# Sixteen cache copies on ScalarE's queue in place of eight on the sync engine's, and the output weights subtracted in half rows

**Profile.** The page is one execution under the profiler, slowest core; times in us unless marked ns, Lnnn a source line. Parts: engine busy times, 40 slices in busy tenths (PEclk is TensorE's granted clock), DMA queues, the critical chain, the costliest instruction groups (busy, mean ns, idle before and its releaser), DMA issues. The chain is left out here.

```text
span 988.6 us, 16307 instructions
## 1 busy us (share of the span) xinstructions
PE 879.1 (89%) x5526; PEld 782.1 (79%) x5526; DVE 579.6 (59%) x1171; ACT 463.5 (47%) x901; POOL 325.3 (33%) x271
## 2 busy tenths in 40 slices
PE   4999769999895999979799999979876799999995
PEld 3988669999785999968699998868765688888874
DVE  5657566775785667586667757866688312332222
ACT  6436444545664554465565436646466313222322
POOL 3336254221644412154443314544016211222111
PEclk9999979999997999999899999989895799999999
DMA  8132112022122112212212131120273435455301
GB/s 255 45 102 84 66 30 60 29 66 81 58 78 66 50 39 66 73 59 82 72 30 59 36 97 59 73 85 9 65 243 109 135 96 167 148 156 171 113 24 43
DMA packets 111959, 83.44 MB, mean 84 GB/s; under 512 B 7618, under 2 KB 106178, under 8 KB 111746
## 3 DMA queue, kind: packets, MB, share of 16 engines
q1 hardware_dynamic: 110722, 78.17, 25.5%
q10 hardware_dynamic: 1152, 4.19, 1.3%
HBM read 65.30 MB, written 25.43 MB: 92 GB/s over the span
## 5 line engine op out<-in xcount | busy, mean ns | idle before, releaser
L698 PE MATMUL proj_bank<-h_hi,w_hi 128*128 128x384 f32 (+1 forms) x768 | 279.3, 364 | 0.0
L700 PE MATMUL proj_bank<-h_hi,w_lo 128*128 128x384 f32 (+1 forms) x768 | 254.7, 332 | 0.0
L699 PE MATMUL proj_bank<-h_lo,w_hi 128*128 128x384 f32 (+1 forms) x768 | 254.1, 331 | 0.0
L1392 DVE TENSOR_TENSOR split<-sc_bank,split 128x512 fp32r<-128x512 f32 (+1 forms) x160 | 101.4, 634 | 117.6 <-ACT split L1078 116.8
L698 PEld LDWEIGHTS proj_bank<-h_hi,w_hi 128*128 128x128 f32 x768 | 147.8, 192 | 19.0 <-issue 15.7
L1656 POOL TENSOR_TENSOR work<-work 128x896 f32<-128x896 f32 (+7 forms) x64 | 95.9, 1503 | 165.8 <-DVE work L1438 165.8
L699 PEld LDWEIGHTS proj_bank<-h_lo,w_hi 128*128 128x128 f32 x768 | 148.1, 193 | 1.9 <-issue 1.9
L1078 ACT ACTIVATE split<-sc_bank 128x512 fp32r<-128x512 f32 (+1 forms) x160 | 87.8, 550 | 129.6 <-PE sc_bank L801 122.6
L700 PEld LDWEIGHTS proj_bank<-h_hi,w_lo 128*128 128x128 f32 x768 | 146.8, 191 | 0.0
L801 PE MATMUL sc_bank<-consts,work 128*128 128x128 f32 x576 | 95.2, 286 | 45.9 <-ACT work L1099 39.4
L801 PEld LDWEIGHTS sc_bank<-consts,work 128*128 128x128 f32 x576 | 73.9, 147 | 56.2 <-ACT work L1099 40.8
(11 more groups left out here) (153 smaller groups left out, 1486.6 us busy)
## 6 DMA issues: line engine op xcount, KB each, us to landing
w_raw<-in_w_in_dram SPq DMA_DIRECT2D x64, 256.0 KB, 2.9
out_dram<-stage SPq DMA_DIRECT2D x32, 192.0 KB
work<-in_x_prompt_dram SPq DMA_DIRECT2D x8, 512.0 KB, 8.4
tables<-in_c_prompt_table_dram ACTq DMA_DIRECT2D x8, 512.0 KB, 4.1
kc<-in_cache_k_sb_dram SPq DMA_DIRECT2D x64, 64.0 KB, 1.9
vc<-in_cache_v_sb_dram SPq DMA_DIRECT2D x64, 64.0 KB, 1.9
wo_raw<-in_w_out_dram SPq DMA_DIRECT2D x8, 512.0 KB, 7.1
kc<-in_cache_k_dil_dram SPq DMA_DIRECT2D x32, 128.0 KB, 2.4
```

The lines of the kernel that those rows point to most:

```text
L698: mm(o, w_hi[s][:, k, :], h_hi[:, k, c0:c0 + n_all], start=(k == 0), stop=False)
L699: mm(o, w_hi[s][:, k, :], h_lo[:, k, c0:c0 + n_all], start=False, stop=False)
L700: last = mm(o, w_lo[s][:, k, :], h_hi[:, k, c0:c0 + n_all], start=False, stop=(k == NK - 1))
L1392: ve.tensor_tensor(a_lo[:, k % 2, 0:n], turn_bank(name, ("T", k))[:, 0:n], a_hi[:, k % 2, 0:n].bitcast(F32), ALU.subtract).then_inc(low_se ...
```

**Timings so far.**

- median of 2 runs: 989.28 us (988.58 to 989.98)
- the profiled execution: 990.4 us, of it 988.6 us span from the first to the last instruction
- busy: PE: 879.1 us (89%)
- DVE, ACT, POOL: 579.6 us (59%), 463.5 us (47%), 325.3 us (33%)
- mean clock granted to PE: 0.948 of full
- DMA packets: 83.44 MB; SP's queue 78.17 MB, ACT's 4.19 MB

**Reference program.**

```python
def prompt_layer(x, ...):                     # 1024 new tokens, one sequence
    h = rmsnorm(x, pre_w)
    q_sb, k_sb, v_sb, g_sb, q_dl, k_dl, v_dl, g_dl = in_projection(h, w_in)
    o_sb = stick_breaking_prompt(q_sb, k_sb, v_sb, sb_b)          # 8 heads of 64
    res = [dilated_prompt(q_dl, k_dl, v_dl, slopes, w, r) for (w, r) in DILATIONS]
    o_dl = combine_by_denominator(...)                            # 8 heads of 64
    m = mix_out(o_sb, g_sb, o_dl, g_dl, sb_w, dl_w, w_out)        # gates, norms, then @ w_out
    return x + rmsnorm(m, post_w), k_sb, v_sb, k_dl, v_dl

def sample_layer(x, k_pool, v_pool, k_win, v_win, page_table, ...):   # 8 sequences, 8 new tokens each
    ...
    k_ext = jnp.concatenate([k_win, k_dl], axis=1)                # 256 cached rows, then 8 new ones
    v_ext = jnp.concatenate([v_win, v_dl], axis=1)
    ...
    return x + rmsnorm(m, post_w), k_sb, v_sb, k_ext, v_ext
```

**Change tried.**

`copy_windows` goes from SP's list. In ACT's list a `copy_window` issues one sequence's keys or values, 512 KB, at the slots 12 and 32 of every phase: keys at 12, values at 32, sequence 2i in the `sb` phase of pair i and 2i + 1 in its `dl` phase. SP waits at the very end for sixteen transfers in place of eight. POOL subtracts each 128 x 1024 piece of the output weights in two instructions of 512 columns; the semaphore is set by the second.

```diff
-            def copy_windows(i):
-                for kv in range(2):
-                    sp.dma_start(win_out[kv][bass.ds(2 * i, 2), 0:win, :], win_rows[kv][bass.ds(2 * i, 2)]).then_inc(rows_out, 16)
...
             def body(i, last):
-                copy_windows(i)
                 projection_traffic(2 * i + 1, 1, i, None if last else (0, i + 1))
...
-            sp.wait_ge(rows_out, 16 * 8)
+            sp.wait_ge(rows_out, 16 * 16)
...
+            def copy_window(i, b, kv):
+                src = win_rows[kv][bass.ds(2 * i + b, 1)]
+                act.dma_start(win_out[kv][bass.ds(2 * i + b, 1), 0:win, :], src).then_inc(rows_out, 16)
...
+                    if first == 0 and s in (12, 32):
+                        copy_window(i, 0 if kind == "sb" else 1, 0 if s == 12 else 1)
...
-                gp.tensor_tensor(wo_lo[:, e, :], wo_raw[:, e, :], wo_hi[:, e, :].bitcast(F32), ALU.subtract)\
-                    .then_inc(wo_set, 1)
+                for cols in (slice(0, 512), slice(512, D)):
+                    ins = gp.tensor_tensor(wo_lo[:, e, cols], wo_raw[:, e, cols], wo_hi[:, e, cols].bitcast(F32), ALU.subtract)
+                ins.then_inc(wo_set, 1)
```

**Predicted.** PE, busy for 89% of the span, was taken to bound the kernel. Terms of -29.3 - 6 - 5.6 + 1 = -39.9 us took 990.4 to 950.5, less 1.1 for the median, forecast as 949 us, range 932 to 968.

**Outcome.** Run time went down by 3.4%.

| | before | after |
|---|---|---|
| median | 989.28 us | 955.56 us (955.46 to 955.66, 2 runs) |
| ratio, 95% interval | | 0.966 (0.962 to 0.970) |
| span of the profiled execution | 988.6 us | 953.7 us |
| mean clock granted to PE | 0.948 | 0.965 |

A forecast was written before the change was run, and what follows sets the result against it.

The forecast's parts named there:

- Term A: PE's four long waits in the sb phases: weights land on time, gain 29.3 us, lower bound 26.87, outer bound 37.65.
- POOL's four waits: POOL's waits for late weights, one per sb phase, 10.91, 7.25, 2.67 and 6.04 us, claimed to go: 26.87 us.
- if all that follows keeps its distance: Behind POOL's waits in the sb phases: PE's waits shrink by just 26.87 us, to 10.8 us.
- the four places: PE's waits of 14.08, 10.41, 6.08 and 7.08 us, one per sb phase, expected to fall to 1 to 3 us.
- Term B: PE at 0.50 clock after its four long waits: 6 us gained, 3 at least, 7.8 at most.
- Full clock behind them: Expected sign in the profile after: PE at full clock behind its four waits in the sb phases.
- Term C: Output weights in phase 8: DVE waits half as long for POOL's subtraction, gain 5.6 us, bounds 0 and 11.2.
- The rival by which the second half always comes first: Output weights: POOL's second half always starts before DVE, so the halves don't help: 955 us, 19%.
- Terms D and E: ACT's sixteen copy issues cost 1 us, bounds 0 and 10; copies delaying loads from their new place cost 0, 4.1 at most.
- Rival (1): Copies still hold back loads from their new place, the waits stay, only the output weights' gain remains: 985 us, 8%.
- Rival (2): ACT stands in each of sixteen issues until its copy has left the queue, 4.1 us each: 1014 us, 3%.
- Rival (4): In the sb phases PE's four waits (37.65 us) and the low clock (7.8 us) go wholly: 939 us, 20%.

The follow-up runs named there:

- splits_later: The changed kernel with POOL's weight splits after a key projection moved back in its list, five and seven slots behind their rows' end, not one and two: 945.28 us.
- no_copies: The changed kernel with its sixteen cache copies left out: 956.28 us, ratio 0.965.
- the quarters: Output weights subtracted in pieces of 256 columns, not 512: 955.46 us on the changed kernel, 940.55 us with the weights' splits also moved back.
- four engines: The kernel before, with each 2 MB of copies as one transfer of four sequences at the same place on SP's queue: 963.33 us.
- queue_only: The kernel before, its copies in their old shape issued by ACT at slot 0 of the sb phases, not by SP: 1036.62 us.
- copies_only: The changed kernel with the output weights subtracted in pieces of 1024 columns again: 962.25 us, ratio 0.972.

**Why the prediction was right, point by point.**

The forecast of 949 us was 6.6 us too low and inside its range; the direction and the chain from the copies to PE are as it says. The sum by its terms, in the profiled executions:

**Term A**, -29.3 forecast, measured 37.65 - 11.84 = -25.8. The mechanism is as forecast: POOL's four waits are gone. This is the mis-sized term, and the step of it that failed is "if all that follows keeps its distance". Two distances changed, in opposite directions. The one from the first `difference` to PE's start, which the prediction expected to shrink by 1.6 us in phases 1, 3 and 5, shrank by 1.2 in each: in phase 1 from 5.30 to 119.94 - 115.86 = 4.08, since with DVE on time the `difference` takes 1.55 us in place of 2.77. But the one from POOL's first split to the `difference`, which the prediction took as fixed, grew by 1.2 to 1.3 us in all four phases: in phase 1 from 126.75 - 122.94 = 3.81 to 115.86 - 110.79 = 5.07. POOL's second cast, now 12 us earlier, falls beside DVE's scan of 2.17 us and takes 1.81 us, where the first takes 0.62. That the scan is the reason is read from where they lie, in all four phases; in splits_later the cast is clear of a scan and takes 0.62 us again, and the subtraction behind it, which has a scan beside it, takes 2.72. In phase 7, whose `difference` was short before, nothing makes up for it: from the first split to PE's start it was 660.60 - 653.11 = 7.49 us and is 632.10 - 623.33 = 8.77, and PE's wait shrinks by 4.8 us where POOL's was 6.04. Over the four places -3.5 us of the 4.8 forecast stand against +5.0 that were not forecast; that the sum lies near the lower bound of 26.87 is luck. What is late next was named rightly, POOL's four split instructions and the `difference` in a row: splits_later takes the splits out of the way and the waits fall below 1 us.

**Term B**, -6 forecast. Behind the four places 15.7 us at half clock became 6.8, in phases 3 and 5 (289.3 to 292.7 and 463.4 to 466.8), so 4.4 us are gained there. A new stretch, 251.8 to 255.2, loses 1.7 again. The `sb` phases are 29.3 us shorter and their waits 25.8, which leaves 3.5 for the clock, near the lower bound, 3. "Full clock behind them" was wrong of two of four: the term took the low clock to follow waits of 6 to 14 us alone, and waits of 3.2 us were followed by it too. That phase 1 ran at 1.00 behind its wait is luck, as the last section shows.

**Term C**, -5.6 forecast. What L1444 takes above its 3.64 us of phase 6 was 15.15 - 3.64 = 11.5 for the same nine (the 11.2 of the prediction sets eight against nine) and is 9.06 - 3.64 = 5.4: halved, as worked out. PE's waits for DVE there fell by 3.2 us, phase 8 is 4.3 us shorter in the profile, and the edit alone gives 5.2 us of time. PE is busy for 51.5 us of phase 8 before and 51.4 after, so the 4.3 us are time that it stood less; which other waits gave the 1.1 beside the 3.2 stays open. The rival by which the second half always comes first (955 us) gave nearly the measured time, for another reason: it had taken away C from a term A that was too large.

**Terms D and E**, +1 and 0 forecast, together 0: no_copies. Each of the sixteen issues, 0.52 to 0.63 us, lies beside an instruction of ACT's own, as the first does beside a logarithm (111.10 beside 111.09 to 111.92), so they don't take ACT's time, and DVE's waits for ACT's high parts went from 116.8 to 112.5 us in total. A copy lands 4.0 to 4.3 us after its issue in the median, the slowest 7.6 (in phase 8, where the output weights come in), and the DMA share in the stretch of the first copy is 0.60 against 0.15.

**The rest** of the 34.9 us are the opening (-1.2), the output stage (-0.6) and the `dl` phases (+0.5), which the change does not touch.

**Rival (1)** held in one half: the queue by itself gives nothing (961.59 against 962.25 us), which is the rule of the Trainium skill (DMA: Bandwidth & Descriptors, "Issuing engines are not separate DMA queues"), and these runs bear it out; the time was not the rival's because the shape carries the gain. **Rival (2)**, ACT held in each issue, has no row for it: none of ACT's sixteen took over 0.63 us. Its row of SP, 21.81 us, was misread: it is three stores in one row with a wait for DVE in between. The issue of the first of the three does stand long, 13.15 us:

```profile
103.42 13.15 SPq L498 DMA_DIRECT2D out_dram<-stage  x1
```

**Rival (4)**, 939 us, would have needed the waits to go wholly. The copies and the halves don't do that; with the splits moved the kernel comes to 945.3 us, with the quarters besides to 940.6.

**What to carry to other kernels.**

A copy from memory to memory whose first dimension is 2 ran on two of the sixteen DMA engines here, and every load that needs all sixteen waited for it: look for a low DMA share (0.15 here) in a stretch in which a load lands late, and change the shape before the queue. When a wait goes, price what comes next on the same engine at its new neighbours: a chain moved 12 us forward met another engine's instruction there, and the distance that I took as fixed grew by 1.2 us at each place. After the transfer was mended, the order of one engine's list, ahead of the instruction that the chain waits for, was worth another 10 us.

**What the runs showed of the hardware that was not expected.**

- The hold of the two engines is the same from SP's and from ACT's queue: 41.7, 41.3, 42.0 and 41.1 us from the issue of the second copy to the landing of the weights in phase 1; with four engines 23.0 (80.4 to 103.4). A second queue lets little past: in the kernel before no packet of a load or store moves between 98 and 116 us, and in queue_only, where copies and loads are on two queues, two packets of 512 bytes get through every 2.4 us (at 98.6, 101.0, 103.5), while 128 of the two loads are left to go.
- Its price goes with the moment: 989 us, 998 us and twice 1036 us for the same copies, issued up to 9 us earlier or later in phase 1. Issuing a badly shaped transfer 8 us earlier, ahead of one more pair of loads, cost 47 us, and 9 us later, right ahead of the same pair, 46.
- A wait's length does not decide the clock by itself. A wait of 3.15 us was followed by 1.00 (119.9) and one of 3.21 by 0.50 (289.3 to 292.7) in the same execution; and the beginning of phase 3, behind PE waits of 2.13 and 2.14 us in the two kernels, is at 0.50 after (the last row of the windows above) and at 1.00 before:

```profile
266.60:270.20 3.60, 3.59 (x22) 3.59 (x23) 2.47 (x5) 1.44 (x3) 2.30 (x1) 1.00 0.18 77
```

- Such a stretch comes and goes between executions of kernels that are alike there: phase 1 takes 83.1 us after the change and 84.4 in copies_only, whose program is the same up to phase 8, with 3.4 us of half clock from the end of a wait of 3.18 us on in the second. Differences of 1.6 us in a phase are therefore not read as an effect of an edit here. The window of copies_only:

```profile
120.45:123.80 3.35, 2.81 (x10) 2.81 (x11) 1.56 (x3) 2.11 (x4) 0.99 (x1) 0.50 0.01 2
```
